# Encoder block with a mixture of experts on eight cores: q copied to SBUF, token rows eight blocks ahead, five weight buffers and chains

**Profiler page.** The page is one execution under the profiler, slowest core; times in us unless marked ns, Lnnn a source line. Parts: engine busy times, 40 slices in busy tenths (PEclk is TensorE's granted clock), DMA queues, the critical chain, the costliest instruction groups (busy, mean ns, idle before and its releaser), DMA issues.

```text
span 1871.7 us, 34423 instructions; the slowest of 8 cores (1826.0 to 1871.7 us)
## 1 busy us (share of the span) xinstructions
PE 1277.8 (68%) x9858; PEld 855.8 (46%) x9858; DVE 838.2 (45%) x1888; ACT 646.1 (35%) x1262; POOL 696.8 (37%) x1035
## 2 busy tenths in 40 slices
PE   2578887887887897898789774367776877770000
PEld 1366666566566565566657653133333433330000
DVE  3235554544544554554555444333343333342454
ACT  1334543433534543444443331133333333330000
POOL 4333433423433443443353222434343433324342
PEclk9799999999999998999999887689998888895555
DMA  9998677877868977976877792598878788858998
GB/s 199 186 140 147 86 109 101 95 100 100 90 95 111 93 117 86 114 108 105 116 85 76 90 94 65 184 297 292 262 244 288 247 284 261 282 186 275 317 309 299
DMA packets 86595, 315.14 MB, mean 168 GB/s; under 512 B 22125, under 2 KB 25582, under 8 KB 80512
## 3 DMA queue, kind: packets, MB, share of 16 engines
q0 software_dynamic: 43328, 167.47, 46.9%
q1 hardware_dynamic: 38480, 128.70, 30.6%
q10 hardware_dynamic: 4608, 16.78, 2.2%
HBM read 389.99 MB, written 143.16 MB: 285 GB/s over the span
## 4 chain that ended last, share of the span: by engine, by line
PE 42%; DMA 22%; DVE 10%; issue 10%; POOL 7%; ACT 5%; another core or an unknown queue 3%; DVEq 1%; ACTq 0%; POOLq 0%; SPq 0%
DMA arena<-h_scr,arena 12%; PE ps L417 10%; DMA arena<-y_scr,arena 7%; PE ps L441 6%; PE ps L585 5%; PE ps L604 4%; PE ps L327 3%; PE ps L338 3%; POOL arena L1334 2%; PE ps L431 2%; DMA arena<-w_in 2%; PE ps L366 2%; PE ps L428 2%; PE ps L307 1%
## 5 line engine op out<-in xcount | busy, mean ns | idle before, releaser
L417 PE MATMUL ps<-arena 128*128 128x256 bf16 x2048 | 282.5, 295 | 77.9 <-DVE arena L936 63.6
L417 PEld LDWEIGHTS ps<-arena 128*128 128x128 bf16 x2048 | 212.4, 106 | 121.0 <-issue 80.2
L1356 POOL TENSOR_TENSOR arena<-arena 128x256 bf16<-128x256 f32 x128 | 92.3, 725 | 400.8 <-DVE arena L992 398.2
L585 PE MATMUL ps<-arena 128*128 128x512 bf16 x768 | 203.7, 411 | 3.3 <-DVE arena L1245 1.7
L1457 POOL DMA_INDIRECT arena<-web_scr,arena x96 | 95.0, 989 | 259.7 <-PE ps L604 252.7
L744 ACT ACTIVATE arena<-ps 128x512 bf16<-128x512 f32 x128 | 76.3, 596 | 302.2 <-PE ps L417 235.2
L992 DVE SCALAR_TENSOR_TENSOR arena<-arena,ps 128x512 f32<-128x512 bf16 x128 | 87.7, 688 | 134.2 <-PE ps L431 126.0
L574 PE MATMUL ps<-arena 128*128 128x128 bf16 x768 | 64.5, 232 | 111.4 <-DMA arena<-h_scr,arena 107.6
L327 PE MATMUL ps<-arena 128*128 128x256 bf16 x1024 | 128.0, 279 | 13.8 <-DMA arena<-w_in 13.8
L707 ACT ACTIVATE arena<-ps,arena 128x512 bf16<-128x512 f32 x188 | 124.8, 683 | 27.4 <-PE ps L366 22.0
L604 PE MATMUL ps<-arena 128*128 128x512 bf16 x384 | 112.4, 419 | 31.3 <-ACT arena L848 26.6
(11 more groups left out here) (203 smaller groups left out, 2412.8 us busy)
## 6 DMA issues: line engine op xcount, KB each, us to landing
web_scr<-we_l POOLq DMA_DIRECT2D x32, 1536.0 KB, 36.3
y_scr<-arena SPq DMA_DIRECT2D x96, 512.0 KB
arena<-x SPq DMA_DIRECT2D x64, 512.0 KB
out<-arena SPq DMA_DIRECT2D x32, 512.0 KB
arena<-out SPq DMA_DIRECT2D x32, 512.0 KB
out<-arena ACTq DMA_DIRECT2D x32, 512.0 KB
h_scr<-arena SPq DMA_DIRECT2D x32, 256.0 KB
arena<-w_in POOLq DMA_DIRECT2D x3, 2048.0 KB, 67.3
```

What stands on the lines that cost most here:

```text
L417: ins = e.matmul(pg[:, half * 256:(half + 1) * 256], lhsT=Win[:, k, base + m * 128:base + (m + 1) * 128], rhs=hT[s % 2][:, k, :], start=(k ...
L585: ins = e.matmul(psb[1 + t % 2][:, :], lhsT=XT[t % 3][:, k, :], rhs=Wge[w][:, k, :], start=(k == 0), stop=(k == 7))
L1356: e.tensor_tensor(out=mergedT[:, m, :], in0=m12[m % 2][:, 0:256], in1=m12[m % 2][:, 256:512], op=ALU.add).then_inc(sem["pool_merge"], 1)
```

**Timings so far.**

| | us |
|---|---|
| median of 3 runs | 1889.84 |
| lowest, highest | 1885.72, 1917.62 |
| profiled execution | 1873.5 |
| its span on the slowest core (core 1) | 1871.7 |
| spans of the eight cores | 1864.2, 1871.7, 1826.0, 1861.9, 1827.5, 1836.1, 1826.8, 1840.9 |

**Task.**

```python
h = rmsnorm(x, g1)
q, k, v, cb, cc, cx, g_attn, g_conv = split(h @ w_in)   # 512,128,128,512,512,512,1024,1024
q, k = rope(rmsnorm(q)), rope(rmsnorm(k))               # 8 query heads, 2 key heads, 64 wide
attn = windowed attention, |i - j| <= 128, with a sink per head
conv = cb * conv3(cc * cx)                              # 3 taps along the sequence
merged = sigmoid(g_attn) * (attn @ w_a) + sigmoid(g_conv) * (conv @ w_c)
x = x + merged @ w_out
h2 = rmsnorm(x, g2)
# router: best of 4 groups, then the best 2 of its 8 experts; 32 experts, 256 hidden columns
out = x + sum over the two experts of gate * (silu(h2 @ w_gate[e]) * (h2 @ w_up[e])) @ w_down[e]
```

**Change tried.** Six things, in the program's order:

1. NB is 95, in 5 chains of 19 blocks with 5 weight buffers; X2N is 25, one x2 tile in every third step.
2. ScalarE copies q (128x512, float32) from PSUM to one of two new SBUF tiles qraw, right after the square; the bank is free with this copy (`act_qc`). q_norm reads qraw. xr is doubled, so q_norm of a tile waits for q_rope of two tiles before.
3. Orders in stage one. VectorE: conv 0, attn_norm, conv 1, q_norm(n, 1), conv 2, conv 3. TensorE: gates 2 ahead of q_transposes(n, 0), and q_transposes(n, 1) behind gates 3; x_transposes(it + 2, 0) ahead of branches 4. ScalarE's copies follow the same order.
4. GpSimd fills the token buffers with zeros in iteration 16, once all branches are done, and issues weights 0 before the gather of the tokens' numbers, after waiting for `dve_widx`, for the gates and for the expert weights' conversion. After ph2 the first loads are tokens 0, tokens 1, weights 1, then tokens and weights in turn from 2 to 5.
5. In turn t GpSimd issues tokens(t+6), which waits for pe_xT = t + 1, and after it weights(t+4), which waits for pe_y = t.
6. The row numbers yslot are made in 16 pieces, one in every fourth step of the blocks (steps 1 to 61), with a last instruction in step 65, in place of before the first block. The tiles for it move to memory that stage two leaves alone.

The diff, cut to its core:

```diff
@@ -23,12 +23,12 @@
-NB = 2 * S // 128 + NE
-NCH = 6
+NB = 2 * S // 128 + NE - 1
+NCH = 5
-X2N = 22
+X2N = 25
...
-        xr = A.alloc(128, F32).rearrange("p (h c) -> p h c", h=8)
+        xr = [A.alloc(128, F32).rearrange("p (h c) -> p h c", h=8) for _ in range(2)]
...
+        qraw = [A.alloc(512, F32) for _ in range(2)]
@@ -331,7 +332,7 @@
-                pq = bank(("q", i), "dve_qxn", 2 * i + 2)
+                pq = bank(("q", i), "act_qc", i + 1)
@@ -528,20 +529,20 @@
                 a_transposes(i1)
+                gates(it, 2)
                 q_transposes(n, 0)
-                gates(it, 2)
-                q_transposes(n, 1)
                 router(p)
                 branches(it, 0)
                 gates(it, 3)
+                q_transposes(n, 1)
                 branches(it, 1)
...
                 gates(it, 6)
+                x_transposes(it + 2, 0)
                 branches(it, 4)
-                x_transposes(it + 2, 0)
@@ -682,6 +683,9 @@
                 e.activation(out=sq, in_=F_of[("q", i)][:, :], func=AF.Square).then_inc(sem["act_qsq"], 1)
+                if i >= 2:
+                    e.wait_ge(sem["dve_qxn"], 2 * (i - 2) + 2)
+                e.activation(out=qraw[i % 2], in_=F_of[("q", i)][:, :], func=AF.Copy).then_inc(sem["act_qc"], 1)
@@ -810,10 +814,10 @@
+                gate_tanh(it, 2)
                 qT_copy(n, 0)
-                gate_tanh(it, 2)
+                gate_tanh(it, 3)
                 qT_copy(n, 1)
-                gate_tanh(it, 3)
@@ -927,12 +931,12 @@
-                if i >= 1:
-                    e.wait_ge(sem["pool_qrope"], i)
                 if i >= 2:
+                    e.wait_ge(sem["pool_qrope"], i - 1)
                     e.wait_ge(sem["pe_qT"], i - 1)
-                q3 = F_of[("q", i)][:, :].rearrange("p (h d) -> p h d", h=8)
+                e.wait_ge(sem["act_qc"], i + 1)
+                q3 = qraw[i % 2].rearrange("p (h d) -> p h d", h=8)
@@ -1153,10 +1157,10 @@
                 h_norm(it + 2, 1)
+                conv(it, 0)
+                attn_norm(i1, 1)
+                conv(it, 1)
                 q_norm(n, 1)
-                conv(it, 0)
-                conv(it, 1)
-                attn_norm(i1, 1)
                 conv(it, 2)
@@ -1228,13 +1232,17 @@
-            for c in range(2):
-                pick = yb[c].rearrange("p (i e) -> p i e", e=NE)
...
+            def slots(t):
+                if t % 4 == 1 and t // 4 < 16:
+                    c, i4 = t // 4 // 8, t // 4 % 8 * 4
+                    pick = dflat.rearrange("p (i e) -> p i e", e=NE)
...
+                if t == 65:
+                    e.scalar_tensor_tensor(out=yslot, in0=pickr, scalar=128.0, in1=dall, op0=ALU.mult, op1=ALU.add).then_inc(sem["dve_slot"], 1)
@@ -1263,6 +1271,7 @@
                     y_copy(t - 1)
+                slots(t)
@@ -1435,63 +1444,67 @@
+                if it == NS:
+                    e.wait_ge(sem["pe_ac"], 8 * NS)
+                    for r in range(XR):
+                        ins = e.memset(xb[r], 0.0)
+                    ins.then_inc(sem["const_pool"], 1)
...
+            e.wait_ge(sem["const_pool"], 2)
+            e.wait_ge(sem["pe_g"], 8 * NS)
+            for r in range(2):
+                e.wait_ge(sem["pc%d" % r], 16 * (NE // 2))
+            e.wait_ge(sem["dve_widx"], 1)
+            weights(0)
             e.wait_ge(sem["dve_row"], 1)
...
             e.wait_ge(sem["ph2"], 1)
             e.wait_ge(sem["dve_idx"], 1)
-            for t in range(3):
+            tokens(0)
+            tokens(1)
+            weights(1)
+            for t in range(2, XR):
                 tokens(t)
-            weights(1)
-            weights(2)
-            for t in range(3, XR):
-                tokens(t)
-            for t in range(3, NCH):
                 weights(t)
             for t in range(1, NB):
-                if t + NCH - 1 < NB:
-                    weights(t + NCH - 1)
-                if t + XR - 1 < NB:
-                    tokens(t + XR - 1)
+                if t == 1:
+                    tokens(XR)
+                tokens(t + XR)
+                if t + NCH - 1 >= XR:
+                    weights(t + NCH - 1)
@@ -1572,8 +1585,8 @@
-                if t % 4 == 0 and t // 4 < X2N:
-                    e.dma_start(out=x2p[t // 4], in_=out[t // 4 * 128:(t // 4 + 1) * 128, :]).then_inc(sem["dx2p"], 16)
+                if t % 3 == 0 and t // 3 < X2N:
+                    e.dma_start(out=x2p[t // 3], in_=out[t // 3 * 128:(t // 3 + 1) * 128, :]).then_inc(sem["dx2p"], 16)
```

More of the change, by code:

```diff
@@ L165, in build_nc @@
         tokidx = L0.alloc(NB, F32).bitcast(I32)
+        Fst = L0.alloc(NE, F32)
+        dF = L0.alloc(NE, F32)
+        pickr = L0.alloc(2 * NT, F32).rearrange("p (c i) -> p c i", c=2)
+        yslot = L0.alloc(2 * NT, F32).bitcast(I32).rearrange("p (c i) -> p c i", c=2)
         persist_end = A0.off
@@ L929, in q_norm @@
                 e.wait_ge(sem["pool_qrs"], i + 1)
[L930 to L931 removed]
                 if i >= 2:
+                    e.wait_ge(sem["pool_qrope"], i - 1)
                     e.wait_ge(sem["pe_qT"], i - 1)
[L934 to L935 removed]
+                e.wait_ge(sem["act_qc"], i + 1)
+                q3 = qraw[i % 2].rearrange("p (h d) -> p h d", h=8)
+                e.tensor_tensor(out=xr[i % 2], in0=q3[:, :, 0:16], in1=rsq[:, :, None].broadcast_to([128, 8, 16]), op=ALU.mult).then_inc(sem["dve_qxn"], 1)
                 e.tensor_tensor(out=qkb[i % 2].rearrange("p (h d) -> p h d", h=8), in0=q3, in1=rsq[:, :, None].broadcast_to([128, 8, 64]), op=ALU.mult).then_inc(sem["dve_qxn"], 1)
@@ L1342, in q_rope @@
                 rs_ = ropeS[:, i:i + 1, :]
-                step(e.tensor_tensor(out=xg, in0=xr, in1=qkg[:, None, 0:16].broadcast_to([128, 8, 16]), op=ALU.mult))
+                step(e.tensor_tensor(out=xg, in0=xr[i % 2], in1=qkg[:, None, 0:16].broadcast_to([128, 8, 16]), op=ALU.mult))
                 e.tensor_tensor(out=rt1.rearrange("p h (t c) -> p h t c", t=2), in0=xg.rearrange("p h (t c) -> p h t c", t=2), in1=rc.broadcast_to([128, 8, 2, 8]), op=ALU.mult)
@@ L1437, in _ @@
                     merge(it, m)
-            e.wait_ge(sem["dve_row"], 1)
-            for r in range(2):
-                e.wait_ge(sem["dtok%d" % r], 64 * (NS // 2))
-            e.indirect_dma_start(out=gtok.rearrange("p n c -> p (n c)"), out_offset=None, in_=tok_d.rearrange("(r n) c -> r (n c)", n=128),
-                                 in_offset=bass.IndirectOffsetOnAxis(ap=row_i[:, 0:1], axis=0), bounds_check=NE * 32 - 1, oob_is_err=False).then_inc(sem["dtokg"], 16)
-            e.wait_ge(sem["dve_widx"], 1)
-            e.wait_ge(sem["ph2"], 1)
+                if it == NS:
[3 more added lines that the diff above has]
+                    ins.then_inc(sem["const_pool"], 1)
             last_w = e.to_reg(NE * 128 - 1)
@@ L1467, in tokens @@
                                      in_offset=bass.IndirectOffsetOnAxis(ap=tokidx[:, b:b + 1], axis=0), bounds_check=last_t, oob_is_err=False).then_inc(sem["dxb%d" % (t % XR)], 16)
-            for r in range(XR):
-                ins = e.memset(xb[r], 0.0)
-            ins.then_inc(sem["const_pool"], 1)
             e.wait_ge(sem["const_pool"], 2)
+            e.wait_ge(sem["pe_g"], 8 * NS)
+            for r in range(2):
+                e.wait_ge(sem["pc%d" % r], 16 * (NE // 2))
+            e.wait_ge(sem["dve_widx"], 1)
             weights(0)
+            e.wait_ge(sem["dve_row"], 1)
+            for r in range(2):
+                e.wait_ge(sem["dtok%d" % r], 64 * (NS // 2))
+            e.indirect_dma_start(out=gtok.rearrange("p n c -> p (n c)"), out_offset=None, in_=tok_d.rearrange("(r n) c -> r (n c)", n=128),
+                                 in_offset=bass.IndirectOffsetOnAxis(ap=row_i[:, 0:1], axis=0), bounds_check=NE * 32 - 1, oob_is_err=False).then_inc(sem["dtokg"], 16)
+            e.wait_ge(sem["ph2"], 1)
             e.wait_ge(sem["dve_idx"], 1)
-            for t in range(3):
+            tokens(0)
+            tokens(1)
+            weights(1)
+            for t in range(2, XR):
                 tokens(t)
-            weights(1)
-            weights(2)
-            for t in range(3, XR):
-                tokens(t)
-            for t in range(3, NCH):
                 weights(t)
             for t in range(1, NB):
-                if t + NCH - 1 < NB:
+                if t == 1:
+                    tokens(XR)
+                tokens(t + XR)
+                if t + NCH - 1 >= XR:
                     weights(t + NCH - 1)
-                if t + XR - 1 < NB:
-                    tokens(t + XR - 1)
             e.wait_ge(sem["dve_slot"], 1)
@@ L1493, in _ @@
             for r in range(YR):
-                e.wait_ge(sem["dys%d" % r], 16 * (NB // YR))
+                e.wait_ge(sem["dys%d" % r], 16 * ((NB - r + YR - 1) // YR))
             for i in range(NT):
```

15 lines of the change are left out of this document (4 added, 11 removed).

**After the run.** Faster: a run takes 4.8% less time than it did.

Over ten runs of each kernel on one chip the median fell from 1883.82 to 1794.43 us; the ratio is 0.952, with a 95% interval of 0.948 to 0.957. I had forecast 1722.5 for it: the gain is 78 us where the sum said 151; between the medians it is 89. By core the gains run from 65 to 114 us; the mean span fell by 83.9 us (1844.4 to 1760.5).

A forecast was written before the change was run, and what follows sets the result against it. Three limits in turn: TensorE's order of work in stage one, something between TensorE and DMA in the blocks, DMA alone in the combine. 88 + 8 + 50 + 5 = 151 us off 1873.5 gives 1722.5 profiled, 1739 as median; range 1695 to 1805.

The forecast's parts named there:

- Part one: Stage one: copying q, doubling xr and reordering gain 88 us, bounds 45 and 112.
- times 15, less some for iterations with other hiccups: Stage one: the gain of 6.0 us per iteration, multiplied by 15 and slightly reduced, gives 88 us.
- The bad end of 45 us: Stage one gains only 3.0 us times 15, as in the last iteration; total 1782 us, chance 0.12.
- the prediction's chain: Stage one, VectorE: 3.3 us, four convs, attn_norm, q_norm and 0.6 us put L431 12.7 us after the second cb projection.
- Part two: Hand-over: hidden memsets and earlier first loads gain 8 us, bounds 3 and 14.
- landing as fast as a lone gather: Hand-over: tokens 0 land in 3 to 4 us, so the first expert matmul runs 12 us earlier.
- Part three: Blocks: one block fewer and earlier token loads gain 50 us, bounds 10 and 85, leaving 436 us.
- two thirds: Blocks: of the 73 us from 2.7 us more lead at 27 stops, only 50 us was taken.
- The rival of the weights as late as the tokens: Blocks: weights arrive as late as tokens did, so the stage gains only 5 us; 1784 us, chance 0.15.
- The slower rival: Blocks: five buffers delay some 34 loads by 3.77 us each, 128 us; 1917 us, slower above 3.0 us per load; chance 0.04.
- Part four: Combine: three x2 tiles less to read at 300 GB/s gain 5 us, bounds 0 and 6.
- The DMA floor of 1704: Blocks reach the limit of DMA, gaining 35 us more than forecast; 1704 us, chance 0.12.

The follow-up runs named there:

- e3: Kernel before with only q copied by ScalarE, xr doubled and the new stage-one orders; 1822.9 us beside 1871.6, ratio 0.970.
- e4: Kernel before with only the new order of GpSimd's loads in the blocks, six chains and buffers kept; 1823.2 us, ratio 0.979, blocks 428 us.
- e1: Changed kernel with all 32 expert-weight conversions moved to the end of stage one; 2217.8 us, only stage one read: core 0 period 59.2 us.
- run 7: Not a run label: the words belong to the sentence that the first iteration's first gates run 7 us earlier.
- e8: Changed kernel with stage one's old orders on all engines, q copy and doubled xr kept; 1791.2 us beside 1883.4 before, no interval.
- e6: Changed kernel with weights 0 issued behind the gather of token numbers instead of ahead; 1772.1 us, ratio to before 0.947.
- e5: Changed kernel with 96 blocks, six chains and six weight buffers again, 22 x2 tiles; 1760.1 us beside 1883.4 before, ratio 0.934.
- e11: Changed kernel with six chains and buffers, 22 x2 tiles, and weights 0 behind the gather; 1760.6 us, ratio to before 0.939.
- e10: Changed kernel with 22 x2 tiles read during the blocks instead of 25; 1752.1 us, ratio to before 0.939.
- later groups: The second and third groups of follow-up runs, e5 up to e8 and e9 up to e11, each group on one chip.
- e9: Changed kernel with 128 more already-met waits on TensorE ahead of its loop; 1751.4 us beside 1865.6 before, ratio 0.941.

**Why the prediction was right or wrong.**

The measured 1794.4 us lie inside the range of 1695 to 1805 but near its upper end, 55 us above the forecast. The change does what it was to do, in the stages it was to do it in; the sizes of its two large parts were off.

**What bounds the kernel** was read rightly: the two waits named in the earlier trace rows were the two that the change removed, and each half is worth 2 to 3% alone (e3, e4).

**Part one, 88 us, was mis-sized: 42 measured.** The mechanism held, and the durations named: the gates' wait gone, L432's wait 2.6 to 2.8 us, the copy 0.59 us, and in e1 the whole path of 12.9 us and 5.5 us per iteration. The step that failed is "times 15, less some for iterations with other hiccups", for which I had in effect taken 2 us. What the traces show in its place, as the mean over the cores: first, in an iteration in which neither TensorE nor ScalarE has a stop without a releaser, the period falls from 64.6 to 59.6 us (63 and 31 of 112 iterations), 4.9 us and not 6.0: 15 us over 14 iterations. The path that I read at 19.47 us takes 18.9 on average in the kernel before, and 13.4 instead of 12.7 after where no such stop lies in it.

Second, the other iterations became more and longer: 23 us. TensorE's late pieces can account for that by themselves: those at place 187 went from 8 stops and 28 us over the cores to 47 and 183, that is 19 us per core, and an estimate from the rows (3.62 or 3.49 instead of 1.95 us for the gates behind, five stops more per core) adds 8 us of half clock. They had been there before, some inside the 4.32 us in which TensorE waited for q_norm anyway. ScalarE's own stops without a releaser also grew, from 188 to 279 us over the cores, 11 us each; how much of the 23 is theirs was not settled.

Third, the first iteration gains nothing and ends 3 us later, 9 us short of its 6: its first gates run 7 us earlier, but the branches then wait 13.1 us for w_r (2.2 before). On core 1 before, on core 0 after:

```profile
118.66 0.60 PE L428 MATMUL ps<-arena 128*128 128x256 bf16 x4 [3.83 <-DMA arena<-w_r]
...
117.12 1.01 PE L429 MATMUL ps<-arena 128*128 128x256 bf16 x4 [12.10 <-DMA arena<-w_r]
```

Together these are 47 us, where 46 are missing. The bad end of 45 us, "conv, the exponentials or a hiccup takes q_norm's place", was met in size, and of its three causes it is the hiccup that the traces show.

The orders were worth more than the prediction's chain said, which had kept attn_norm only as 1.04 us ahead of the last conv: without the swap it stops TensorE itself (e8).

**Part two, 8 us: 5.6.** The memsets and the early exit came as worked out. The step that failed is "landing as fast as a lone gather": it was no lone gather. I counted what weights 0 gain from leaving early and not that the gather of the numbers is queued behind them. 12 us instead of 2.6 (e6); in the kernel before it had landed 2.8 us after its issue.

**Part three, 50 us: 34.** Late weights next was right. But "two thirds" of 73 us held several effects that I had not priced one by one. The lead of the tokens alone, with six buffers, is worth 61 us (e4); the fifth buffer gives 12 back net (e5, e11), and the tiles some 4 (e10). That leaves 45; the other 11 are open, though some is a matter of the chip, as the blocks with five buffers take 445 to 450 us in the later groups and 453 in the result. The loss of lead for the weights, which I had in the 11.3 against 8.6, costs more than the mean lead says: gate_up waits 35 us for weights in e4 and 53 here. The rival of the weights as late as the tokens (a gain of 5) went too far: 53 us are about half of the 112 us for which TensorE had waited for tokens before (means of the cores). The slower rival's 3.0 us per load was far off, as its "against" had said.

**Part four, 5 us: 2.7,** and taken back in the blocks (e10).

**The forecast of 1739** needed stage one, the hand-over and the blocks all at their middle; the outcome is that of two shortfalls together, for which 0.12 and 0.15 had stood singly. It still lies in the range because the bad ends had been carried along; the late pieces of program and w_r, behind most of part one's shortfall, stood in no term. The DMA floor of 1704 was not near: a share of 0.88.

**What to carry to other kernels.**

When a regular stall of some microseconds is removed, what had fallen inside it comes to light: look in the trace for stops without a releaser on the engine that is to become dense, before multiplying a per-iteration gain by the number of iterations. A transfer that is moved ahead in a queue delays each small one behind it on which an address calculation hangs (12 us here, where it takes 2.6 ahead of it). And a change that trades a buffer for a block, or moves a load from a stage at its DMA limit to one near it, should be run as two changes: the half alone (e4) was worth more in its stage than the whole.

**What the hardware showed that I had not expected.**

TensorE's program arrives by DMA during the run, in packets of 16,384 bytes, 256 instructions, one every 15 us in stage one here (484 packets over the eight cores between 150 and 1040 us). Most of these pieces cost nothing, but 47 of them stopped TensorE for 1.5 to 8.1 us, and behind the stops at the attention transposes the gates ran at the lower clock (3.49 and 3.62 us instead of 1.95 in the rows read). Which places in the work suffer is set by the number of instructions ahead of them: 128 more moved them (e9).
